# Branch A's output projection, and the last four tiles of branch B's, with 512 moving columns and a sum on VectorE; own banks for the first output products

### Which function is being tuned?

```python
y_a = (_conv_module(a_val, a_glu, dw_w, dw_b, ln_g, ln_b) * jax.nn.silu(z_a)) @ w_pw_a
...
y_b = (attn * jax.nn.silu(z_b)) @ w_o_b
gates = jax.nn.sigmoid(g_logits + b_gate)
g_a, g_b = gates[..., :D_MODEL], gates[..., D_MODEL:]
merged = g_a * y_a + g_b * y_b
return x + merged @ w_out
```

### Which lines change?

All eight YA tiles and YB tiles 4 to 7 go through `wide_group`: the high part and the rest of the data lie side by side, so one matmul of 512 columns multiplies both by the high weights, and a second of 256 columns adds high data x rest of weights to the left half. The right half holds high weights x rest of data. For a YB tile VectorE gates both halves in one operation into m2 and adds them in a second. For a YA tile ScalarE first copies the right half to SBUF (low_a, two buffers), VectorE adds it to the left half, and the work goes on as before. The first two OUT products take the banks pC and pO in place of two of the rotating ones.

```diff
@@ -69,6 +69,7 @@
 NS = 4
 VP = 4
 LEAD = 3
+WIDE_FROM = 4
 WARM, WARM_ROUNDING = 10, 2
 
 
@@ -134,6 +135,10 @@
         if group:
             self.done += 1
             self.index[what] = self.done
+
+    def borrow(self, what, bank):
+
+        self.bank[what] = (bank, self.uses[bank])
 
     def rotate(self, what):
         self.take(what, f"pg{self.turn % 3}")
@@ -182,15 +187,18 @@
         p.rotate(("YB", m))
     for what in ("VAR", "RLN"):
         p.rotate_a(what)
-    p.take(("TA", 0), "pC", False)
-    p.take(("TA", 1), "pO", False)
+    p.borrow(("TA", 0), "pC")
+    p.borrow(("TA", 1), "pO")
     p.rotate_a(("TA", 2))
     p.rotate_a(("TA", 3))
     for m in range(KT):
         p.rotate(("YA", m))
     for half in range(2):
         for t in range(2):
-            p.rotate(("OUT", half, t))
+            if half:
+                p.rotate(("OUT", half, t))
+            else:
+                p.take(("OUT", half, t), ("pC", "pO")[t])
     return p
 
 
@@ -298,10 +306,12 @@
         rbs = work[:, vb_at + TT * P:vb_at + TT * P + KV]
         m1 = work[:, t_at:t_at + KT * OWN].rearrange("p (k t) -> p k t", k=KT)
         sq = work[:, ln_at:ln_at + KT * OWN].rearrange("p (k t) -> p k t", k=KT)
+        m2 = work[:, ln_at:ln_at + 2 * OWN].rearrange("p (s t) -> p s t", s=2)
         dln = work[:, ln_at + (KT + 1) * OWN:ln_at + (KT + 2) * OWN]
         res = work[:, k_at:k_at + 2 * D].rearrange("p (t d) -> p t d", t=2)
         sqj = work[:, c_at:c_at + CH]
         squares = work[:, c_at + CH:c_at + CH + CH // 2]
+        low_a = work[:, c_at + 2 * CH:c_at + 3 * CH].rearrange("p (b t) -> p b t", b=2)
 
         assert ln_at + (KT + 2) * OWN <= bt_end and at[0] <= 21820
 
@@ -342,7 +352,7 @@
         ya_ok, mt_ok, mg_hi = (sem(n) for n in ("ya_ok", "mt_ok", "mg_hi"))
         fg_ok, wgt_ok, osq_ok, oms_ok, ors_ok, y_ok, y0_ok = (sem(n) for n in (
             "fg_ok", "wgt_ok", "osq_ok", "oms_ok", "ors_ok", "y_ok", "y0_ok"))
-        res_ok, osq_own = sem("res_ok"), sem("osq_own")
+        res_ok, osq_own, low_ok, whole_ok, m1_ok = sem("res_ok"), sem("osq_own"), sem("low_ok"), sem("whole_ok"), sem("m1_ok")
 
         def rows_of(t):
             return min(P, KV - t * P)
@@ -830,6 +840,10 @@
             for m in range(KT):
                 p = PIECE[("YA", m)] + LEAD
                 split_hi(p)
+                act.wait_ge(g_done, PLAN.index[("YA", m)])
+                if m >= 2:
+                    act.wait_ge(whole_ok, m - 1)
+                nc.scalar.activation(low_a[:, m % 2, :], bank_of(("YA", m))[:, OWN:2 * OWN], ACT.Copy).then_inc(low_ok, 1)
                 act.wait_ge(mt_ok, m + 1)
                 nc.scalar.activation(mg[:, m, 0, :], bank_of(("YA", m))[:, 0:OWN], ACT.Copy, scale=0.5).then_inc(mg_hi, 1)
             for p in range(PIECE[("YA", KT - 1)] + LEAD + 1, NP_):
@@ -1122,6 +1136,15 @@
 
             def gate_b(m):
                 dve.wait_ge(g_done, PLAN.index[("YB", m)])
+                if m >= WIDE_FROM:
+                    if m > WIDE_FROM:
+                        dve.wait_ge(m1_ok, m - WIDE_FROM)
+                    nc.vector.scalar_tensor_tensor(m2, gb[:, m, :].unsqueeze(1).to_broadcast([P, 2, OWN]), 1.0,
+                                                   bank_of(("YB", m))[:].rearrange("p (s t) -> p s t", s=2), ALU.add,
+                                                   ALU.mult).then_inc(bank_free(("YB", m))[0], 1)
+                    dve.wait_ge(*bank_free(("YB", m)))
+                    nc.vector.tensor_tensor(m1[:, m, :], m2[:, 0, :], m2[:, 1, :], ALU.add).then_inc(m1_ok, 1)
+                    return
                 nc.vector.scalar_tensor_tensor(m1[:, m, :], gb[:, m, :], 1.0, bank_of(("YB", m))[:, 0:OWN], ALU.add,
                                                ALU.mult).then_inc(bank_free(("YB", m))[0], 1)
 
@@ -1180,8 +1203,10 @@
                     layernorm(m)
                 split_lo(PIECE[("YB", m)] + LEAD)
             for m in range(KT):
-                dve.wait_ge(g_done, PLAN.index[("YA", m)])
+                dve.wait_ge(low_ok, m + 1)
                 b = bank_of(("YA", m))[:, 0:OWN]
+                nc.vector.tensor_tensor(b, b, low_a[:, m % 2, :], ALU.add).then_inc(whole_ok, 1)
+                dve.wait_ge(whole_ok, m + 1)
                 nc.vector.scalar_tensor_tensor(b, ga[:, m, :], 1.0, b, ALU.add, ALU.mult).then_inc(ya_ok, 1)
                 dve.wait_ge(ya_ok, m + 1)
                 nc.vector.tensor_tensor(b, m1[:, m, :], b, ALU.add).then_inc(mt_ok, 1)
@@ -1259,6 +1284,23 @@
                 if KT - 1 in ks:
                     mm.then_inc(g_done, 1)
 
+            def wide_group(p, what, src, ready=None, asides=()):
+
+                out, both = bank_of(what), src.rearrange("p k s t -> p k (s t)")
+                claim(what)
+                for k in range(KT):
+                    if ready is not None:
+                        pe.wait_ge(*ready(k))
+                    if (what[1], k) in asides:
+                        asides[what[1], k]()
+                    if k:
+                        nc.tensor.matmul(out[:, 0:OWN], ws[:, p % NS, 1, k * P:(k + 1) * P], src[:, k, 0, :], start=False, stop=False)
+                    mm = nc.tensor.matmul(out[:], ws[:, p % NS, 0, k * P:(k + 1) * P], both[:, k, :], start=(k == 0),
+                                          stop=(k == KT - 1))
+                    if k == 0:
+                        nc.tensor.matmul(out[:, 0:OWN], ws[:, p % NS, 1, 0:P], src[:, 0, 0, :], start=False, stop=False)
+                mm.then_inc(g_done, 1)
+
             def token_products(out, src, k, t0, rows, p, lo_shift=0):
 
                 for xpart, wpart in PASSES:
@@ -1466,12 +1508,14 @@
                 tile_group(PIECE[("YB", m)], ("YB", m), tb, slice(0, OWN), lambda k: (tb_lo, k + 1), range(KT - 1, KT))
             for m in range(3, KT):
                 weights(PIECE[("YB", m)])
-                tile_group(PIECE[("YB", m)], ("YB", m), tb, slice(0, OWN), None, range(KT),
-                           {(3, 4): variances, (4, 3): spread_deviation})
+                if m < WIDE_FROM:
+                    tile_group(PIECE[("YB", m)], ("YB", m), tb, slice(0, OWN), None, range(KT), {(3, 4): variances})
+                else:
+                    wide_group(PIECE[("YB", m)], ("YB", m), tb, None, {(4, 3): spread_deviation})
             for m in range(KT):
                 p = PIECE[("YA", m)]
                 weights(p)
-                tile_group(p, ("YA", m), ta, slice(0, OWN), (lambda k: (ta_lo, k // 2 + 1)) if m == 0 else None)
+                wide_group(p, ("YA", m), ta, (lambda k: (ta_lo, k // 2 + 1)) if m == 0 else None)
             for t in range(2):
                 claim(("OUT", 0, t))
             for k in range(KT):
```

### Where does the old version spend its time?

One profiled execution on the slowest core, in us unless ns is written; L12 is line 12 of the kernel. 1 busy time (PEld: TensorE's weight loads), 2 busy tenths in 40 slices (PEclk: granted clock), 3 DMA queues, 4 the chain that ended last, 5 costly groups with the idle time before them and its releaser, 6 DMA issues.

```text
span 388.1 us, 7459 instructions; the slowest of 8 cores (387.0 to 388.1 us)
## 1 busy us (share of the span) xinstructions
PE 380.3 (98%) x2770; PEld 364.7 (94%) x2770; DVE 272.6 (70%) x658; ACT 225.5 (58%) x418; POOL 240.4 (62%) x139
## 2 busy tenths in 40 slices
PE   8999999999999999999999999999999999999993
PEld 8768879999999999999999999999999999999882
DVE  3498475797578867858758877686687676755653
ACT  2673566377458447557547646745764867845432
POOL 2338306666867976776776786796757558676201
PEclk9999999999999999999999999999999999999998
DMA  7975626748446536545545544643554353675522
GB/s 187 320 219 168 203 70 192 238 139 265 145 125 201 167 109 172 160 130 155 162 154 154 176 117 146 187 152 110 170 148 150 115 160 88 185 212 186 169 90 108
DMA packets 25571, 63.09 MB, mean 163 GB/s; under 512 B 2752, under 2 KB 9920, under 8 KB 25536
## 3 DMA queue, kind: packets, MB, share of 16 engines
q1 hardware_dynamic: 23792, 59.74, 52.1%
q10 hardware_dynamic: 1744, 2.89, 2.0%
HBM read 59.21 MB, written 3.41 MB: 161 GB/s over the span
## 4 chain that ended last, share of the span: by engine, by line
PE 86%; DMA 4%; DVE 3%; issue 2%; SPq 1%; ACT 1%; POOL 1%; POOLq 0%
PE pg L1257 67%; DMA raw<-w 4%; PE pa L1372 3%; PE pg L1265 3%; PE pO L1397 3%; PE pa L1382 3%; PE pg L1306 1%; PE pa L1265 1%; PE pC L1265 1%; DVE xg L882 1%; ACT ws L593 1%; PE pa L1257 1%; POOL ws L513 1%; SPq L447 1%; DVE work L1214 0%
## 5 line engine op out<-in xcount | busy, mean ns | idle before, releaser
L513 POOL TENSOR_TENSOR ws<-raw,ws 128x1024 fp32r<-128x1024 f32 x81 | 197.9, 2448 | 108.0 <-ACT ws L593 107.9
L1257 PE MATMUL pg<-h,ws 128*128 128x256 f32 (+2 forms) x1920 | 247.3, 288 | 0.0
L1257 PEld LDWEIGHTS pg<-h,ws 128*128 128x128 f32 x1920 | 242.6, 190 | 0.1
L593 ACT ACTIVATE ws<-raw 128x1024 fp32r<-128x1024 f32 x94 | 98.1, 1050 | 13.4 <-PE pg L1265 3.9
L906 DVE SCALAR_TENSOR_TENSOR pC<-work,pC 128x256 f32<-128x256 f32 x224 | 94.9, 482 | 0.7
L664 ACT ACTIVATE work<-work 128x216 f32<-128x216 f32 (+1 forms) x32 | 16.1, 505 | 16.6 <-DVE work L964 16.6
L862 DVE TENSOR_TENSOR ws<-raw,ws 128x1024 fp32r<-128x1024 f32 x13 | 19.1, 1470 | 6.8 <-ACT ws L593 6.6
L1265 PE MATMUL pg<-ws,h 128*128 128x512 f32 x96 | 21.9, 389 | 0.0
L1306 PE MATMUL pg<-ws,xg 128*128 128x512 f32 x72 | 21.1, 401 | 0.5 <-DVE xg L882 0.5
L1265 PEld LDWEIGHTS pg<-ws,h 128*128 128x128 f32 x96 | 18.0, 188 | 3.7
L1257 PE MATMUL pg<-xg,ws 128*128 128x256 f32 x168 | 21.4, 284 | 0.0
(11 more groups left out here) (164 smaller groups left out, 425.0 us busy)
## 6 DMA issues: line engine op xcount, KB each, us to landing
raw<-w SPq DMA_DIRECT2D x94, 512.0 KB, 4.3
work<-v_d SPq DMA_DIRECT2D x48, 60.0 KB
v_d<-work ACTq DMA_DIRECT2D x8, 256.0 KB, 3.2
work<-xt SPq DMA_DIRECT2D x7, 288.0 KB, 9.1
work<-et SPq DMA_DIRECT2D x8, 180.0 KB, 4.3
raw<-w SPq DMA_DIRECT2D x4, 256.0 KB, 6.3
work<-xo SPq DMA_DIRECT2D x1, 1024.0 KB, 9.0
work<-fg SPq DMA_DIRECT2D x1, 512.0 KB, 6.9
```

Of the source, the lines that this page charges most:

```text
L513: nc.gpsimd.tensor_tensor(ws[:, p % NS, 1, :], raw[:, p % NS, :], ws[:, p % NS, 0, :].bitcast(F32), ALU.subtract).then_inc(w_lo[p % NS], 1)
L593: nc.scalar.activation(ws[:, p % NS, 0, :], raw[:, p % NS, :], ACT.Copy).then_inc(w_hi, 1)
L1257: mm = nc.tensor.matmul(out, ws[:, p % NS, wpart, k * P:(k + 1) * P], src[:, k, xpart, cols], start=(k == 0 and xpart == 1), stop=(k == KT ...
```

### How fast was the old version?

| | us |
|---|---|
| median of 3 executions (lowest, highest) | 389.56 (389.38, 406.74) |
| the profiled execution | 389.85 |
| its span on the slowest core | 388.1 |
| TensorE matmul busy in the span | 380.3 |
| VectorE, ScalarE, GpSimd busy in the span | 272.6, 225.5, 240.4 |

### Faster or slower?

The edit cost 0.88% of the run time.

| | before | after |
|---|---|---|
| median time, us (lowest) | 389.50 (389.26) | 392.81 (392.32) |
| ratio of the runs, 95% interval | | 1.0088 [1.0075, 1.0100] |
| profiled execution, us | 389.85 | 392.67 |
| span of its slowest core, us | 388.1 | 390.9 |
| matmuls; TensorE busy, us | 2770; 380.3 | 2674; 379.7 |

The kernel became 3.3 us slower. Repeated beside the kernel before on the chip of a later experiment, it took 392.95 against 389.38 us (1.0085 [1.0066, 1.0104]). In the first four experiments every execution had cores at a granted clock of 0.92, which take some 18 us longer, so there the spans of the cores at 0.99 or more (the undisturbed cores) are compared, by their median: 387.2 us for the kernel before on both chips of the experiments, and 390.2 us for the changed one.

A forecast was written before the change was run, and what follows sets the result against it. The prediction took TensorE to bound the kernel where the change acts. From 389.56 us it took 1.3 for the wide groups and added 0.5 for TensorE's waits at the end of YA: 388.8 us, range 387.8 to 390.6.

The forecast's parts named there:

- A wide group saves 0.11 us, twelve save 1.3: TensorE, wide groups: 8 x (227 + 120) ns = 2.77 us each, 0.11 us less; twelve give back 1.3 us.
- The loop takes 3.1 us per tile, a little more where VectorE splits weights: ScalarE and VectorE, YA tiles: copy, add, gate, add, round, split take 3.1 us, over TensorE's 2.77 us.
- VectorE's longer gates let it start nearly 1 us late: VectorE, YB tiles: gates some 0.7 us longer per tile make it start YA nearly 1 us late.
- A lag of 2.8 us costs nothing, since TensorE wants a bank back only two groups later; what exceeds it and late weights cost 0.5 us: End of YA: banks wanted back after 5.5 us, so 2.8 us lag is free; excess and late weights cost some 0.5 us.
- The rest of the lag is made up in OUT: OUT: needs the last tile only at its step 7 and has its own banks, so the remaining lag is made up.
- The other side: handshakes make the loop 3.9 us and the time 395: YA loop: handshake waits make it 3.9 us, eight tiles lag 9 us, about 395 us; no separate chance given.

The follow-up runs named there:

- the first four experiments: Against the changed kernel (390.2 us): only branch A wide, 388.0; sum with one PSUM input, 387.8; ScalarE's split moved into its gap, 387.0; both edits, 386.2 us.

### Why was the prediction wrong?

The kernel was forecast at 388.8 us (387.8 to 390.6) and took 392.8, 3.3 us more than before. The main cause: VectorE fell so far behind TensorE that its halves of the weight splits came too late. TensorE waited for them up to five times, 2.2 us in all on the slowest core, and the end of the kernel, which hangs on the same chain of weight splits and on VectorE, moved with them. Two delays did this together. VectorE started branch A's tiles 2.1 us late (the copy was done at 339.3, the add began at 341.44), because two sums of two SBUF tensors took 1.79 and 1.91 us instead of 0.43 beside GpSimd. And the loop of ScalarE and VectorE took 3.0 to 3.3 us per tile against 2.80 on TensorE, so the late start was never made up.

By the spans of the cores at the full granted clock, the whole change cost 3.0 us against the kernel before. With branch B alone wide, which leaves the late start alone, the time stayed (387.3 against 387.2 us); with branch A alone wide, which leaves the slow loop alone, it rose by 0.8. With either delay taken out of the full change it came to + 0.6 us (sum with one input from PSUM) and - 0.2 us (ScalarE's split moved into its gap), with both taken out to - 1.0 us. Measured from that - 1.0, the slow loop alone costs 1.6 us, the late start alone 0.8, and both 4.0: neither is free, and together they cost more than their sum. The traces show where. From the gate of YB tile 3 to OUT's start the slow loop alone cost nothing and the late start alone 0.5 us, but both 1.9 (33.8, 34.3 and 35.7 us, with 33.8 for neither). In OUT the slow loop alone took 22.8 to 24.0 us, the late start alone 22.0 to 22.3, and both 23.1 to 24.3, with 22.0 for neither: that part comes mainly from the slow loop.

VectorE of the kernel before, its halves of the weight splits (line 862 subtracts one SBUF tensor from another), and GpSimd beside the last of them (start us, us, instruction):

```profile
353.06 1.22 DVE L862 TENSOR_TENSOR ws<-raw,ws 128x1024 fp32r<-128x1024 f32 x1
...
363.91 2.35 DVE L862 TENSOR_TENSOR ws<-raw,ws 128x1024 fp32r<-128x1024 f32 x1 [1.00 <-ACT ws L593]
```

```profile
362.35 2.83 POOL L513 TENSOR_TENSOR ws<-raw,ws 128x1024 fp32r<-128x1024 f32 x1 [3.35 <-ACT ws L593]
```

- *A wide group saves 0.11 us, twelve save 1.3.* The mechanism was right, the size a little high: by its own terms, 8 x 347 ns = 2.78 us, it is 0.10 and 1.25 us, and groups took about 2.80 us, so that with both delays removed the kernel was 1.0 us faster.
- *The loop takes 3.1 us per tile, a little more where VectorE splits weights.* Right: 3.01 to 3.03 and 3.3 us.
- *VectorE's longer gates let it start nearly 1 us late.* This failed. It was 2.1 us. The gate's second operation was priced by its length alone; it reads both inputs from SBUF, and GpSimd was splitting weights beside two of the four. The trace of before had the sign: the split of line 862 took 1.22 us as a rule and 2.35 us at 363.91, while GpSimd was at work from 362.35 to 365.18. With the sum reading one input from PSUM it took 0.42 us in the same place.
- *A lag of 2.8 us costs nothing, since TensorE wants a bank back only two groups later; what exceeds it and late weights cost 0.5 us.* This is the step that the forecast failed by. TensorE never waited for a bank. The tighter resource was the weight pieces, which VectorE splits only after its work on a tile. In the kernel before, the piece for the last YA tile was ready at 354.28 and wanted at about 356.9 (OUT's start less one group of 2.88 us), a slack of some 2.6 us, of which the longer loop itself takes an estimated 0.9 us (one more copy and one more add, 0.42 + 0.47). With the late start, and a loop slower than TensorE's groups, the split ended at 357.16, 0.8 us after TensorE could have gone on. The piece for YA tile 1 had only 1.1 us of slack (ready at 338.50, wanted at about 339.6, seven groups before OUT), and TensorE's first wait, 0.2 us, came there. Over the stretch up to OUT the late pieces cost 1.9 us, of which the wide groups gave 0.9 back.
- *The rest of the lag is made up in OUT.* It wasn't. Of the 3.3 us, 2.3 arose between OUT's start and VectorE's first add of the last product. TensorE waited 0.8 and 0.4 us there, again for VectorE's splits; one of these took 3.00 us beside GpSimd's, where the kernel before has 2.35. And GpSimd's last split began 5.8 us after OUT's start instead of 2.5, so the transfer of a later piece (5.6 us) and the splits that follow it came late. Even the slow loop alone does this: with only branch A wide VectorE took up the last YA tile 2.8 us after OUT's start, and its 0.8 us arose in OUT.
- *The other side: handshakes make the loop 3.9 us and the time 395.* The direction came true, the mechanism didn't; the loop was as short as forecast.

Slower transfers aren't the reason: the one in the last chain took 5.6 us against 6.1 in the kernel before, where it began 3.3 us earlier counted from OUT's start and cost nothing (22.0 us on all eight cores). Once it begins late its length counts, and this makes the cores of the changed kernel differ: on the core where it took 3.9 us the loss in OUT was 1.1 us, on the slowest 2.3.

### What carries over to other kernels?

When a change puts operations on engines beside the critical one, compare their loop with the critical engine's period, and list everything that hangs behind their work in the same queues, weight preparation too, not only the buffers of the changed tiles: the smallest slack decides. Delays that cost little one by one (0.8 and 1.6 us here) cost more than their sum once they pass that slack together (4.0 us), so a loop must be shorter than the period if any lag is to be made up. Order an engine's independent work into the gap in which it waits for its partner: here, moving ScalarE's split of the next weights between its copy and its rounding alone turned + 3.0 us into - 0.2.

### What did the runs show of the hardware?

A VectorE sum of 256 columns with both inputs in SBUF, begun while GpSimd ran an operation on SBUF tensors, took 1.79 us (1.91 at a second tile) instead of 0.43 and ended 0.28 us after it both times; with one input in PSUM it took 0.42 us beside the same operation of GpSimd. All eight cores showed it at the same two tiles, within 0.02 us. It agrees with the Trainium skill, "SBUF — State Buffer", section "Who interferes with whom", which calls the shared port pair an exclusive lock. Merging two 256-column matmuls into one of 512 saved about 10 ns each (0.08 us for the eight of a group), at a mean granted clock of 0.994 to 0.998 on the cores of both kernels.
